# First tokens and weights in alternating pieces, the first two projections by row block, and fill products moved, in a one-core decoder step

## The edit

- The first weight block and the tokens are loaded as: columns 0 to 511 of the weight block (row blocks 0 and 1) and tokens of row blocks 0 and 1; the same for row blocks 2 and 3; then the other half of the tokens; then the other half of the weights.
- Projections 0 and 1 run row block by row block, both in turn, each as its piece and its scaled tokens are there; the sum of squares comes ahead of the last row block. Projection 2 reads `xn` and is multiplied by `rstd_b` when VectorE evicts it.
- ScalarE scales six of the eight row blocks, VectorE two (four each before).
- `h_t` is made in four parts instead of two, after the keys and values are evicted.
- Three decay steps and their exponential go ahead of the tokens, the rest (`softplus`) behind the second convolution; the key and value copies behind the first; `keys_major` one projection later.
- Fill products: 14 instead of 22 at the start, 2 new ahead of the last `token_rows`, 5 new ahead of the first gather.
- GpSimd's last split waits with its second subtraction until VectorE's first one-hot is done.

```diff
@@ sync
-            for half, sem in enumerate((s.xa_loaded, s.xb_loaded)):
-                k = slice(KB // 2 * half, KB // 2 * (half + 1))
+            head = blocks[:, trunk_slot(0), :]
+            for part, sem in enumerate((s.head_loaded0, s.head_loaded1)):
+                c, k = slice(2 * COLS * part, 2 * COLS * (part + 1)), slice(2 * part, 2 * part + 2)
+                eng.dma_start(head[:, c], w_in[0][:, c]).then_inc(sem, 16)
                 eng.dma_start(x_raw[:, k, :], x_cols[:, k, :]).then_inc(sem, 16)
+            eng.dma_start(x_raw[:, KB // 2:, :], x_cols[:, KB // 2:, :]).then_inc(s.xr_loaded, 16)
+            eng.dma_start(head[:, 4 * COLS:], w_in[0][:, 4 * COLS:]).then_inc(block_full[trunk_slot(0)], 16)
...
@@ gpsimd, split(m)
                     if i:
                         eng.wait_ge(s.split_sub, 4 * m + 1)
+                    if i and m == KB - 1:
+                        eng.wait_ge(s.gather_oh, 1)
...
@@ scalar
+            eng.wait_ge(s.head_loaded0, 32)
+            x_scale(0)
+            eng.wait_ge(s.sp_step, 3)
+            act(sm[:, 8:16], sm[:, 0:8], ACT.Exp).then_inc(s.sp_exp, 1)
+            eng.wait_ge(s.head_loaded1, 32)
+            x_scale(2)
+            act(sq[:, 0:KB // 2, :], x_raw[:, 0:KB // 2, :], ACT.Square).then_inc(s.sq_done, 1)
+            eng.wait_ge(s.xr_loaded, 16)
+            for k in range(KB // 2, KB):
+                x_scale(k)
...
@@ tensor
-            keep_warm(22, bank[7])
+            keep_warm(14, bank[7])
...
+            w = blocks[:, trunk_slot(0), :].rearrange("p (k c) -> p k c", k=KB)
+            for k in range(KB):
+                if k == 0:
+                    eng.wait_ge(s.head_loaded0, 32)
+                elif k == 2:
+                    eng.wait_ge(s.head_loaded1, 32)
+                elif k == 4:
+                    eng.wait_ge(block_full[trunk_slot(0)], 16)
+                if k in (1, 3):
+                    eng.wait_ge(s.xn_v, (k + 1) // 2)
+                else:
+                    eng.wait_ge(s.xn_a, k // 2 + 1 if k < 4 else k - 1)
+                for n in range(2):
+                    m = mm(proj_bank(n)[:, 0:T], w[:, k, P * n:P * (n + 1)], xn[:, k, :], start=(k == 0), stop=(k == KB - 1))
+                    if k == KB - 1:
+                        m.then_inc(s.proj_done, 1)
+                if k == KB - 2:
+                    norm_sum()
+
+            for n in range(2, 2 * N_WIN):
...
-                    elif n == 2 and k % 4 == 0:
-                        eng.wait_ge(s.h_ready, k // 4 + 1)
+                    if n == 3 and k % 2 == 0:
+                        eng.wait_ge(s.h_ready, k // 2 + 1)
...
-                           (xn if n < 2 else h_t)[:, k, lo:T], start=(k == 0), stop=(k == KB - 1))
+                           (xn if n == 2 else h_t)[:, k, lo:T], start=(k == 0), stop=(k == KB - 1))
...
-                {0: norm_sum, 1: lambda: None, 2: after_kv, 3: keys_major}.get(n, lambda: None)()
+                {2: after_kv, 4: keys_major}.get(n, lambda: None)()
...
             for m in range(KB):
                 out_block(m)
+            keep_warm(2, bank[0])
             token_rows(KB - 1)
...
                 if first:
+                    keep_warm(5, bank[7])
                     slot_rows(q, 5)
...
@@ vector
+            eng.wait_ge(s.xn_a, KB - 2)
+            eng.wait_ge(s.xn_v, 2)
+            for part in range(KB // 2):
+                k = slice(2 * part, 2 * part + 2)
+                eng.tensor_tensor(h_t[:, k, :], xn[:, k, :], rstd_b.unsqueeze(1).to_broadcast([P, 2, T]), ALU.mult)\
+                   .then_inc(s.h_ready, 1)
+            eng.wait_ge(s.proj_done, BLK_XR + 1)
+            eng.tensor_tensor(xr[:, 0, PAD:PAD + T], proj_bank(BLK_XR)[:, 0:T], rstd_b, ALU.mult).then_inc(s.xr_ready, 1)
...
+                if j == 0:
+                    token_major()
+                elif j == 1:
+                    softplus()
```

More of the change, by code:

```diff
@@ L136 @@
 SEMS = """
-xa_loaded xb_loaded x_loaded consts_loaded tables_loaded rows_loaded state_loaded wgate_loaded keys_loaded bias_loaded
+head_loaded0 head_loaded1 xr_loaded x_loaded consts_loaded tables_loaded rows_loaded state_loaded wgate_loaded keys_loaded bias_loaded
 extra_full0 extra_full1 fnorm_loaded router_loaded cache_loaded newkv_loaded zeroed consts_set squares sumsq rp_step half_full rrow_done rrow_ready xe_ready
-wr_scaled first_gather first_ready root rstd_ready xn_a xn_v sq_done sq_add sum_done y_scaled inv_ready h_ready kv_evac gr_sig proj_done
-proj_evac xr_ready kv_tr kvtok_ready kd_tr kd_ready conv_step conv_ready sp_in sp_exp
+wr_scaled first_gather first_ready root rstd_ready xn_a xn_v sq_done sq_add sum_done y_scaled inv_ready h_ready kv_evac gates_sig proj_done
+proj_evac xr_ready kv_tr kvtok_ready kd_tr kd_ready conv_step conv_ready sp_exp
 sp_step gate_done gate_evac staged kc_ready decay_ready tanh_ready ix_ready var_ready
@@ L144 @@
 q2_ready d_p_tr d_p_ready q2_p_tr q2_p_ready d_pv_done d_pv_ready q2_pv_done q2_pv_ready sinkcol_step
-x_biased x_negmax x_sink_exp x_exp x_scaled ga_sig attn_gated wout_used final_added x2_ready
+x_biased x_negmax x_sink_exp x_exp x_scaled attn_gated wout_used final_added x2_ready
 split_copy split_sub h2_tr logits_done negtop top_exp selb_ready rank_done flag_ready cast_ready gather_oh weight_oh
@@ L352, in _ @@
                 src = w_in[n] if n < N_WIN else w_out[n - N_WIN]
-                eng.dma_start(blocks[:, trunk_slot(n), :], src).then_inc(block_full[trunk_slot(n)], 16)
+                if n:
+                    eng.dma_start(blocks[:, trunk_slot(n), :], src).then_inc(block_full[trunk_slot(n)], 16)
                 if n == 10:
@@ L462, in _ @@
             eng.tensor_copy(h_out[:, :, :], xc[:, :, L - 1:T]).then_inc(s.staged, 1)
-            eng.wait_ge(s.gr_sig, 1)
+            eng.wait_ge(s.gates_sig, 1)
             for g in range(KB // 2):
@@ L501, in _, with x_scale @@
             eng.wait_ge(s.consts_set, 2)
-            act(stat[:, 12:13], eps[:, :], ACT.Sqrt)
[L503 to L510, removed]
+            act(stat[:, 15:16], eps[:, :], ACT.Exp)
+            eng.dma_start(keep[:, :], c_in[:, 0:C_KEEP]).then_inc(s.consts_loaded, 16)
+            def x_scale(k):
+                act(xn[:, k, :], x_raw[:, k, :], ACT.Copy, scale=vec[:, NRM + k:NRM + k + 1]).then_inc(s.xn_a, 1)
+            eng.wait_ge(s.rows_loaded, 16)
+            eng.wait_ge(s.head_loaded0, 32)
[8 more added lines that the diff above has]
+                x_scale(k)
+            act(stat[:, 12:13], eps[:, :], ACT.Sqrt)
             eng.wait_ge(s.sum_done, 1)
             act(rstd_b, bank[7][:, 0:T], ACT.Sqrt, bias=eps[:, :], scale=1.0 / D).then_inc(s.root, 1)
-            eng.wait_ge(s.sp_in, 1)
-            act(sm[:, 8:16], sm[:, 0:8], ACT.Exp).then_inc(s.sp_exp, 1)
             def evac(n, dst, **kw):
@@ L531, in _ @@
             for j in range(KB):
-                evac(BLK_XR + j, xr[:, j, PAD:PAD + T]).then_inc(s.xr_ready, 1)
-                act(xc[:, j, :], proj_bank(BLK_XR + j)[:, 0:T], ACT.Identity, bias=vec[:, CB + j:CB + j + 1],
+                if j:
+                    evac(BLK_XR + j, xr[:, j, PAD:PAD + T]).then_inc(s.xr_ready, 1)
+                else:
+                    eng.wait_ge(s.xr_ready, 1)
+                act(xc[:, j, :], proj_bank(BLK_XR + j)[:, 0:T] if j else xr[:, j, PAD:PAD + T], ACT.Identity,
+                    bias=vec[:, CB + j:CB + j + 1],
                     scale=vec[:, CW + 8 * PAD + j:CW + 8 * PAD + j + 1]).then_inc(s.proj_evac, 1)
@@ L608, in _ @@
                 if st == 2 * KB:
-                    act(g_r[:, :, N_META:T], g_r[:, :, N_META:T], ACT.Sigmoid).then_inc(s.gr_sig, 1)
+                    act(g_r[:, :, N_META:T], g_r[:, :, N_META:T], ACT.Sigmoid).then_inc(s.gates_sig, 1)
                     eng.wait_ge(s.proj_evac, BLK_GA + KB // 2 - 2)
-                    act(g_a[:, 0:KB // 2, N_META:T], g_a[:, 0:KB // 2, N_META:T], ACT.Sigmoid).then_inc(s.ga_sig, 1)
+                    act(g_a[:, 0:KB // 2, N_META:T], g_a[:, 0:KB // 2, N_META:T], ACT.Sigmoid).then_inc(s.gates_sig, 1)
                 if st == 9:
@@ L912, in last_pv @@
                 m.then_inc(s.q2_pv_done, 1)
-            for n in range(2 * N_WIN):
+            w = blocks[:, trunk_slot(0), :].rearrange("p (k c) -> p k c", k=KB)
[8 more added lines that the diff above has]
+                    eng.wait_ge(s.xn_v, (k + 1) // 2)
+                else:
+                    eng.wait_ge(s.xn_a, k // 2 + 1 if k < 4 else k - 1)
[6 more added lines that the diff above has]
+            for n in range(2, 2 * N_WIN):
                 if n % 2 == 0:
@@ L925, in _ @@
                 for k in range(KB):
-                    if n == 0:
-                        eng.wait_ge(s.xn_v if k % 2 else s.xn_a, k // 2 + 1)
-                    elif n == 2 and k % 4 == 0:
-                        eng.wait_ge(s.h_ready, k // 4 + 1)
+                    if n == 3 and k % 2 == 0:
+                        eng.wait_ge(s.h_ready, k // 2 + 1)
```

(55 more changed lines are left out.)

## What the kernel has to compute

```
h = rmsnorm(x, norm_mix)                     # x: 280 x 1024
xr, q, k, v, g_rnn, g_attn = split(h @ w_in) # w_in: 1024 x 4352
y_rnn = rg_lru(causal_conv(xr), gates, softplus(-lru_lambda))
y_attn = window_attend(q, k, v, sinks)
x = x + concat(sigmoid(g_rnn)*y_rnn, sigmoid(g_attn)*y_attn) @ w_out
x = x + moe(rmsnorm(x, norm_ffn))            # top 4 of 32 experts, w_up, w_down
y = rmsnorm(x, norm_final)
```

## Baseline

| | before |
|---|---|
| time, median of 3 runs | 1165.78 us |
| the profiled execution: its time / its span | 1167.68 us / 1165.9 us |
| PE busy over the span | 1121.5 us (96%) |
| DVE, ACT, POOL busy | 305.7, 228.2, 34.0 us |
| chain that ended last | PE 58%, DMA 34%, DVE 4%, ACT 2% |
| HBM read | 436.79 MB |
| granted clock, mean | 0.995 |

### Profiler output for the unedited kernel

The page is one execution under the profiler, slowest core; times in us unless marked ns, Lnnn a source line. Parts: engine busy times, 40 slices in busy tenths (PEclk is TensorE's granted clock), DMA queues, the critical chain, the costliest instruction groups (busy, mean ns, idle before and its releaser), DMA issues.

```text
span 1165.9 us, 15036 instructions
## 1 busy us (share of the span) xinstructions
PE 1121.5 (96%) x5794; PEld 497.7 (43%) x5796; DVE 305.7 (26%) x766; ACT 228.2 (20%) x640; POOL 34.0 (3%) x69
## 2 busy tenths in 40 slices
PE   8999999999999999999999999999999999999997
PEld 5687778843333333333333333323232323232322
DVE  5465543031121312212121212121212121212022
ACT  2564363421010202020101011101010101010102
POOL 0100012210000000000000000000000000000000
PEclk9999999999999999999999999999999999999999
DMA  9643636779999999999999999999999999999995
GB/s 362 210 178 109 188 105 264 319 297 409 424 428 427 428 426 427 429 428 428 427 428 429 429 427 429 427 429 428 428 429 429 427 428 429 428 426 428 427 428 202
DMA packets 39375, 438.63 MB, mean 376 GB/s; under 512 B 6576, under 2 KB 8896, under 8 KB 10416
## 3 DMA queue, kind: packets, MB, share of 16 engines
q1 hardware_dynamic: 38568, 436.17, 90.0%
q10 hardware_dynamic: 768, 1.94, 0.5%
HBM read 436.79 MB, written 2.41 MB: 377 GB/s over the span
## 4 chain that ended last, share of the span: by engine, by line
PE 58%; DMA 34%; DVE 4%; ACT 2%; issue 1%; SPq 0%; DVEq 0%; ACTq 0%
PE bank L1130 21%; DMA ring<-in_w_up 21%; DMA ring<-in_w_down 12%; PE bank L1168 12%; PE bank L930 8%; PE bank L975 5%; PE bank L1079 3%; PE bank L1058 2%; PE bank L1009 1%; PE bank L1090 1%; DMA ring<-in_w_in 1%; PE bank L815 1%; PE bank L1082 1%; DVE area L1551 1%; PE bank L1055 0%
## 5 line engine op out<-in xcount | busy, mean ns | idle before, releaser
L1130 PE MATMUL bank<-ring,area 128*64 128x512 f32 x2032 | 461.3, 598 | 17.1 <-DMA ring<-in_w_up 17.1
L1130 PEld LDWEIGHTS bank<-ring,area 128*64 128x64 f32 x2032 | 136.3, 137 | 315.9 <-issue 261.0
L1168 PE MATMUL bank<-ring,area 128*64 128x512 f32 x1008 | 230.0, 598 | 2.4 <-DMA ring<-in_w_down 2.4
L930 PE MATMUL bank<-ring 128*128 128x264 f32 (+1 forms) x544 | 131.4, 397 | 2.2 <-DMA ring<-in_w_in 2.0
L1539 DVE TENSOR_TENSOR x_tok<-x_tok,bank 128x512 f32<-128x512 f32 x60 | 41.3, 688 | 324.3 <-PE bank L1079 324.3
L1168 PEld LDWEIGHTS bank<-ring,area 128*64 128x64 f32 x1008 | 67.2, 136 | 124.3 <-issue 117.2
L698 ACT ACTIVATE area<-area 128x256 f32<-128x256 f32 x64 | 24.7, 412 | 459.5 <-DVE area L1551 459.5
L930 PEld LDWEIGHTS bank<-ring 128*128 128x128 f32 x544 | 102.2, 192 | 26.3 <-issue 4.6
L1576 DVE TENSOR_TENSOR area<-area 128x1024 f32<-128x1024 f32 x15 | 18.4, 1225 | 239.5 <-ACT area L708 239.5
L1079 PE MATMUL bank<-area 128*128 128x512 f32 x128 | 71.5, 643 | 0.0
L975 PE MATMUL bank<-area,ring 128*128 128x264 f32 x256 | 59.0, 389 | 0.0
(11 more groups left out here) (253 smaller groups left out, 614.9 us busy)
## 6 DMA issues: line engine op xcount, KB each, us to landing
ring<-in_w_up SPq DMA_DIRECT2D x127, 2048.0 KB, 31.0
ring<-in_w_down SPq DMA_DIRECT2D x55, 2048.0 KB, 31.8
ring<-in_w_in SPq DMA_DIRECT2D x17, 1024.0 KB, 7.1
ring<-in_w_down SPq DMA_DIRECT2D x16, 1024.0 KB, 31.6
ring<-in_w_out SPq DMA_DIRECT2D x8, 1024.0 KB, 5.0
area<-in_w_up SPq DMA_DIRECT2D x1, 2048.0 KB, 26.5
area<-in_w_down SPq DMA_DIRECT2D x1, 2048.0 KB, 7.6
ring<-in_x_cols SPq DMA_DIRECT2D x2, 560.0 KB, 4.6
```

What stands on the lines that cost most here:

```text
L930: m = mm(proj_bank(n)[:, 0:T - lo], w[:, k, P * (n % 2):P * (n % 2) + P], (xn if n < 2 else h_t)[:, k, lo:T], start=(k == 0), stop=(k == K ...
L1130: m = mm(bank[2 * h + n][64 * e:64 * e + 64, :], xe[:, k, 64 * e:64 * e + 64], w[:, kk, e, NB * n:NB * (n + 1)], start=False, stop=(k == K ...
L1168: m = mm(bank[4 + c][64 * e:64 * e + 64, :], y_t[:, f, 64 * e:64 * e + 64], w[:, c, e, j, :], start=False, stop=(f == KB - 1), skip_group_ ...
```

## Forecast, written ahead of the run

Where the change acts, TensorE was taken to set the pace; head and first gather savings gave 1165.8 - 4.9 - 1.9 = 1159.0 us, range 1157.2 to 1161.8. Chances: faster 0.93, within 0.2% 0.05, slower 0.02.

## On the chip

About level: a run takes 0.24% less time than it did.

The changed kernel took 1163.24 us (median of 8 runs, 1163.01 to 1164.16), the kernel before 1165.83 us in the same comparison (8 runs, 1164.85 to 1168.77): a ratio of 0.9976, 95% interval 0.9967 to 0.9986. It is 2.6 us faster; 6.8 us had been forecast. The execution of the kernel before that was profiled was itself a long one (1167.68 us); the profiled one of the changed kernel took 1163.39 us, close to its median. The two spans, 1165.9 and 1161.5 us, therefore differ by more than the medians do.

The account below looks back on a forecast made before the run.

Parts of the forecast that it names:

- 4.9 us won in the head: Head: first two projections end near 14.3 us at full clock, the third follows about 5.1 us earlier; 4.9 us counted.
- the first piece lands near 5.4 us and TensorE starts near 5.9: Head: 536 KB of weights and tokens land near 5.4 us, as the first 560 KB of tokens did; scaled by about 5.9.
- 1.9 us won at the first gather: First gather: the late subtraction and five fill products in the 1.46 us wait; 1.9 us counted.
- the half-clock stretch at 243 us: First gather: fill products keep the clock up, so 3.3 us of gather at half clock shrink by about 1.6 us.
- The other part: First gather: holding GpSimd's last subtraction back frees about 0.5 us of the 1.46 us wait; first one-hot took 1074 ns, median 548.
- the third projection follows at once: Head: the third projection starts right after the first two, near 14.3 us, instead of at 19.46 us behind the normalized tokens.
- what is won ahead of the experts reaches the end: Expert stage: transfers run at about 428 GB/s without pause from the first freed ring slot, so both savings reach the end.
- the strongest way to the other side: Pieces land late, head runs at half clock, late subtraction delays a transfer: 6.8 us lost, about 2 added, 1168 us; slower 0.02.

Follow-up runs that it names:

- the head of the change alone: The changed kernel without 2 and 5 fill products at the first gather and without GpSimd's last subtraction waiting for the first one-hot: 1163.23 us.
- its four variants: The changed kernel without the gather part, 1163.23 us; with the first two pieces as one, 1163.83; with them contiguous in DRAM, 1162.16; with tokens first, 1165.03.
- tokens first: The changed kernel loading both token halves first, then the first weight block in two halves (4 KB of each 8 KB row): 1165.03 us.

## Afterwards

### Why the prediction was wrong

The change makes the kernel 2.6 us faster (1165.83 to 1163.24 us) because TensorE, whose products make up most of the chain of work ahead of the expert stage, starts its first projection earlier and then runs through the third without a stop. Against a profile of the kernel before with the clock at full speed in the head and at the gather, the first product moved from 9.54 to 7.73 us (1.8 us), the third projection from 18.03 to 16.10 us (1.9 us), the first transfer of expert weights from 183.20 to 181.09 us (2.1 us), and the span from 1163.8 to 1161.5 us (2.3 us). That this is the main cause is shown by parts: with the head of the change alone the kernel took 1163.23 us, with the part at the first gather alone (seven fill products and GpSimd's late subtraction) 1165.29 us.

The direction was right, the size was not: 6.8 us were forecast. Point by point:

- Forecast: 4.9 us won in the head, from a third projection at 14.3 us instead of 19.46 (5.1 us). It began at 16.10 us, and two terms were mis-sized. The forecast took the 5.73 us of the first projection, with 3.4 us of them at half clock, as what the kernel always does. When the unchanged kernel was profiled again, this projection took 4.04 us and the third began at 18.03 instead of 19.46 us. So 1.4 us of the forecast gain belonged to the profiled execution. The 5.73 us came back once, in the profile of the part at the gather alone, and that execution was again a long one: 1167.57 us where the median was 1165.29. The other term is the next point, 1.8 us. What remains is 1.9 us, the gain of the third projection.
- Forecast: the first piece lands near 5.4 us and TensorE starts near 5.9. It started at 7.73 us, 1.8 us late. Half of the engines' reports on the piece had come by 5.0 us, but the last engine reported at 7.0 us. The time of landing was taken from transfers of tokens, and said nothing of part rows of the weights. With the first two pieces stored contiguously in DRAM, at the same row size and order, TensorE started at 6.16 us and the kernel took 1162.16 us, 1.1 us less than with the change. But the third projection still came at 15.43 us and not at 14.3, as TensorE now waited 0.91 us for the other half of the first weight block; the forecast had no term for this wait. The two pieces loaded as one, with rows twice as long, did not help (first product at 8.49 us, 1163.83 us).
- Forecast: 1.9 us won at the first gather. Nothing of it can be told from the scatter of the times. 1.6 us of it were the half-clock stretch at 243 us, which is in one profile of the unchanged kernel and not in the other, nor in the profile with the head of the change alone, though all three have the same 1.46 us of idle time ahead. The other part came about: the first one-hot shrank from 1074 to at most 558 ns, and TensorE passed the gather 0.4 us further ahead (2.54 us against 2.11 at the start of the expert weights). Holding back GpSimd's split delayed the one transfer that waits for it by 0.4 us. In the stream of weights the change was still 0.4 us ahead of the kernel with the head alone, from 100 to 400 MB (0.1 us of it from the start), but its last expert products began 0.1 us later (1141.65 against 1141.52 us); where the lead went stays open.
- Forecast: the third projection follows at once. It does. This part is what lets the early start through: the reciprocal of the root ended at 17.78 us in the changed kernel, so a third projection on normalized tokens could not have begun before it, 1.7 us after 16.10. This is read from the trace; no run without it was made, so the shares of the early start and of this part are not shown apart.
- Forecast: what is won ahead of the experts reaches the end. It does: in the expert stage the weights ran at 428 GB/s in both kernels, and against the unchanged kernel's second profile the lead was 2.5 to 2.6 us at 100, 200, 300 and 400 MB, and 2.3 us in the span.
- Named as the strongest way to the other side: the pieces land late, and the head runs at half clock. They did land late. The clock stayed at 1.00 in the head all the same, in the profile of the change and in those of its four variants, and the late landing cost less than the change won.

The failed step is thus the reading of the base line: a clock that had fallen in one profiled execution was booked as a cost of every execution, 1.4 us in the head and 1.6 us at the gather. Its sign was on the page: that execution took 1167.68 us where the median was 1165.78. The late landing comes second, with 1.8 us.

The Trainium skill (TensorE: Matmul & The Clock Gate, What's actually happening) says that the number of slow products at a kernel's start is "run-variable". The traces agree: the same 22 fill products took 6.31 us in one execution and 7.87 us in another. With the longer fill the gap behind it was 0.67 us instead of 1.97, and the first projection ran at full clock.

### What to carry to other kernels

Before a stretch at half clock, or any odd long instruction, is booked as a gain, compare the profiled execution's own time with the median: one that is 1.9 us above it has costs that the others don't have, and a second profile of the unchanged kernel tells which. When a first load is cut into pieces so that work can start earlier, look at when the last of the 16 engines reports and not at the mean rate, and lay the pieces out contiguously in DRAM where the layout is free. A gate in a pipeline of two engines has two ends: the wait that frees VectorE here moved one transfer back by 0.4 us and the next ones forward by as much, and both belong in the sum.

### What the runs showed of the hardware that was not expected

- Part rows of the 8 KB weight rows came slowly at first and spread the transfer engines: 221 GB/s between 7 and 8 us with 4 KB of each row and no tokens in turn, 263 GB/s between 4 and 6 us with 2 KB pieces in turn with tokens, and 3 us between the first and the last report of the first piece. The same rows stored contiguously ran at 343 GB/s between 4 and 6 us, and token rows of 4480 of 8960 bytes at 409. That the place in DRAM matters at the same row size is shown; as weights and tokens were moved together in that run, their shares are not. Nor are part rows always slow: between 9 and 10 us the changed kernel took mostly the other half of the same weight rows, 4 KB of each, and ran at 434 GB/s. What makes the difference was not tested.
- The Trainium skill (DMA: Bandwidth & Descriptors, Specifications) puts the smallest transfer for line rate at 512 bytes, and (Perfetto Trace Analysis, DMA Optimizations) expects a gain from going from 2 KB to 4 or 8 KB. Here rows of 2 KB ran at 343 GB/s or 263 by their place, so size alone did not decide. Rows twice as long did run faster, at 287 to 336 GB/s between 4 and 7 us against 237 to 288, but the larger piece that they made up came no sooner.
- A gap alone does not settle whether the clock falls. It fell after 1.97 us idle ahead of the first projection (kernel before) and after 2.64 us (the gather part alone), but not after 0.67 us (kernel before, second profile), 1.79 us (the change) or 3.19 us (tokens first). At the first gather the same 1.46 us of idle time was followed by a fall in one profile of three.
- The same program on the same data had its clock fall twice in one profiled execution and not at all in another, and the median times hide it. The kernel before scattered over 1164.26 to 1168.70 us in 30 runs, the changed one over 1163.01 to 1164.16 us in 8. The mean clock of each run goes with a part of this: of the 30, the four at 0.995 are those at 1167.42 to 1168.70 us. It does not explain all of it, as a run at 0.998 took 1167.28 us and one at 0.999 took 1166.54 us.
